# Low parts of the first 24 weight pieces on GpSimd, and a 512-column chunk in the first group

### What does this kernel compute?

```python
def hybrid_layer(x, c_act, ...):
    mod = c_act @ ada_w + ada_b
    sh_a, sc_a, gt_a, sh_m, sc_m, gt_m = jnp.split(mod[:, None, :], 6, axis=-1)
    h = rms_norm(x, norm_mix) * (1.0 + sc_a) + sh_a
    (cq, ckv, kr, fq, fk, fv, ff,
     nq, nkc, nvc, nks, nvs, nkw, nvw, ng) = jnp.split(h @ w_in, split_points, axis=-1)
    o_mla = mla_mixer(cq, ckv, kr, ...)   # compressed queries and keys, w_uq and w_ukv
    o_fox = fox_mixer(fq, fk, fv, ff, fox_b_f)
    o_nsa = nsa_mixer(nq, nkc, nvc, nks, nvs, nkw, nvw, ng, ...)
    o = jnp.concatenate([rms_norm(o_mla, g_mla), rms_norm(o_fox, g_fox), rms_norm(o_nsa, g_nsa)], axis=-1)
    x = x + gt_a * (o @ w_out)
    h = rms_norm(x, norm_mlp) * (1.0 + sc_m) + sh_m
    u = jnp.square(jax.nn.relu(h @ mlp_w1))
    return x + gt_m * (u @ mlp_w2)
```

### What does the change do?

POOL makes the low parts of the first 24 pieces, right behind its first `pow`; VectorE skips them and waits, ahead of its low part of piece 24, until all 24 are made. `vc` (512 columns) takes the place of `ckv` (320) in the first group of both layers, and `ckv` that of `vc`. With it go their accumulators, the steps of their evacuations and transpositions, the order of the two buffers for evacuated chunks, and the wait for the sine and cosine tables.

```diff
 CHUNKS = {
-    "cq": ("w_in", 0, 512, 0), "ckv": ("w_in", 512, 320, 1), "kc": ("w_in", 3268, 384, 2),
-    "vc": ("w_in", 3652, 512, 0), "uq0": ("uq", 0, 384, 1), "uq1": ("uq", 384, 384, 2),
+    "cq": ("w_in", 0, 512, 0), "ckv": ("w_in", 512, 320, 0), "kc": ("w_in", 3268, 384, 2),
+    "vc": ("w_in", 3652, 512, 1), "uq0": ("uq", 0, 384, 1), "uq1": ("uq", 384, 384, 2),
...
-    for name in ("cq", "ckv", "kc"):
+    for name in ("cq", "vc", "kc"):
         ORDER += [name] * 2
-ORDER += ["vc"] * 8 + ["uq0"] * 2 + ["uq1"] * 2
+ORDER += ["ckv"] * 8 + ["uq0"] * 2 + ["uq1"] * 2
...
-    for q, name in ((22, "cq"), (24, "ckv"), (28, "kc"), (34, "vc"), (36, "uq0"), ...
+    for q, name in ((22, "cq"), (24, "vc"), (28, "kc"), (34, "ckv"), (36, "uq0"), ...
...
-    steps = [(24, "cq0"), (25, "cq1"), (26, "ckv0"), (27, "kr"), (30, "nq7"), (31, "kcT"), (36, "vcT"), (37, "ks"),
+    steps = [(24, "cq0"), (25, "cq1"), (26, "ks"), (27, "vcT"), (30, "nq7"), (31, "kcT"), (36, "ckv0"), (37, "kr"),
...
+POOL_LO = 24
...
                 else:
                     gp.tensor_tensor(rstd[:, m:m + 1], ms[:, m:m + 1], mhalf[:, 0:1], ALU.pow).then_inc(rstd_done, 1)
+                if r == 0:
+                    for Q in range(POOL_LO):
+                        w = CHUNKS[PIECES[Q][1]][2]
+                        pool.wait_ge(hi_done, Q + 1)
+                        gp.tensor_tensor(w_lo[:, Q % RING, :, 0:w], w_raw[:, RING_NO["lo", Q] % RAW, :, 0:w],
+                                         w_hi[:, Q % RING, :, 0:w].bitcast(F32), ALU.subtract).then_inc(lo_done, 1)
...
                     elif name == "ckv":
-                        if l == 0:
-                            dve.wait_ge(trig_done, 1)
...
                     elif name == "vc":
+                        if l == 0:
+                            dve.wait_ge(trig_done, 1)
                         rope_heads(y, 256, 2).then_inc(full, 1)
...
-                    if j:
-                        dve.wait_ge(split_done, split_value(l, "kcT"))
+                    if not j:
+                        dve.wait_ge(split_done, split_value(l, "vcT"))
...
             for Q in range(ALL):
                 l, chunk, p = PIECES[Q]
-                lo(Q, CHUNKS[chunk][2] if type(chunk) is str else 512)
+                if Q == POOL_LO:
+                    dve.wait_ge(lo_done, POOL_LO)
+                if Q >= POOL_LO:
+                    lo(Q, CHUNKS[chunk][2] if type(chunk) is str else 512)
                 after(Q)
```

More of the change, by code:

```diff
@@ L194 @@
     side(F + 12, ("fill", l, "n1", 3), 0)
-    for q, name in ((22, "cq"), (24, "ckv"), (28, "kc"), (34, "vc"), (36, "uq0"), (40, "uq1"), (48, "kv0"), (54, "vs"),
+    for q, name in ((22, "cq"), (24, "vc"), (28, "kc"), (34, "ckv"), (36, "uq0"), (40, "uq1"), (48, "kv0"), (54, "vs"),
                     (56, "kv1"), (72, "vw"), (89, "nqa"), (104, "nqb"), (112, "fq"), (120, "fk"), (128, "fv")):
@@ L386 @@
 for l in range(LAYERS):
-    names = ["n1y0" if l == 0 else "n1y0a", "n1y1", "n1y2", "n1y3"] + ["cq", "ckv", "kc", "vc", "uq0", "uq1", "kv0", "vs", "kv1", "nqa", "nqb",
+    names = ["n1y0" if l == 0 else "n1y0a", "n1y1", "n1y2", "n1y3"] + ["cq", "vc", "kc", "ckv", "uq0", "uq1", "kv0", "vs", "kv1", "nqa", "nqb",
                                              "fq", "fk"]
@@ L398 @@
             y_last[slot] = (l, second)
-Y_LAST_T = {"cq": "cq1", "ckv": "kr", "kc": "kcT", "vc": "ks", "uq0": "uq0r", "uq1": "uq1r", "vs": "kw", "kv0": "k0",
+Y_LAST_T = {"cq": "cq1", "ckv": "kr", "kc": "kcT", "vc": "vcT", "uq0": "uq0r", "uq1": "uq1r", "vs": "kw", "kv0": "k0",
             "kv1": "k1", "nqa": "nqa1", "nqb": "nqb1", "fq": "fq1", "fk": "fk1"}
```

### What does the profiler show before the change?

One profiled execution on the slowest core, in us unless ns is written; L12 is line 12 of the kernel. 1 busy time (PEld: TensorE's weight loads), 2 busy tenths in 40 slices (PEclk: granted clock), 3 DMA queues, 4 the chain that ended last, 5 costly groups with the idle time before them and its releaser, 6 DMA issues.

```text
span 2470.5 us, 29668 instructions
## 1 busy us (share of the span) xinstructions
PE 2373.6 (96%) x11277; PEld 1969.3 (80%) x11277; DVE 1775.3 (72%) x2116; ACT 1203.5 (49%) x1646; POOL 23.7 (1%) x50
## 2 busy tenths in 40 slices
PE   3799999989999999999999999999999999999998
PEld 3677888768888888888878887878788888888887
DVE  7988988778777777887767788677566455555555
ACT  3256555445534434434445666455553453453453
POOL 1000000000000000000000000000000000000000
PEclk9899999999999999999999999999999999999999
DMA  9979986789889889888867788466577666666663
GB/s 368 382 242 351 314 281 210 256 292 324 286 306 308 291 317 323 304 316 300 296 228 266 264 268 281 137 213 213 180 253 256 188 186 195 185 185 197 187 188 127
DMA packets 318612, 633.91 MB, mean 257 GB/s; under 512 B 20428, under 2 KB 41352, under 8 KB 317832
## 3 DMA queue, kind: packets, MB, share of 16 engines
q1 hardware_dynamic: 314432, 625.49, 75.9%
q10 hardware_dynamic: 4040, 6.54, 0.8%
HBM read 629.85 MB, written 2.10 MB: 256 GB/s over the span
## 4 chain that ended last, share of the span: by engine, by line
PE 84%; DVE 8%; DMA 4%; issue 2%; ACT 2%; POOL 0%; SPq 0%; ACTq 0%; POOLq 0%; DVEq 0%
PE acc L1668 18%; PE acc L1670 18%; PE acc L1669 18%; PE pair L1668 7%; PE pair L1670 7%; PE pair L1669 7%; DMA arena<-in_ada_w 3%; DVE ada_acc L1137 3%; DVE w_lo L1197 2%; PE bank_T L1533 1%; PE bank_T L1578 1%; PE pair L1716 1%; PE bank_O L1533 1%; PE acc L1688 1%; PE acc L1689 1%
## 5 line engine op out<-in xcount | busy, mean ns | idle before, releaser
L1197 DVE TENSOR_TENSOR w_lo<-w_raw,w_hi 128x1024 fp32r<-128x1024 f32 (+3 forms) x828 | 981.5, 1192 | 376.7 <-ACT w_hi L732 376.0
L732 ACT ACTIVATE w_hi<-w_raw 128x1024 fp32r<-128x1024 f32 (+3 forms) x828 | 850.1, 1033 | 729.6 <-PE acc L1670 440.3
L1668 PE MATMUL acc<-w_hi,hT_hi 128*128 128x512 f32 (+3 forms) x1536 | 608.1, 396 | 24.8 <-DVE hT_lo L1311 12.7
L1670 PE MATMUL acc<-w_lo,hT_hi 128*128 128x512 f32 (+3 forms) x1536 | 589.4, 384 | 0.0
L1669 PE MATMUL acc<-w_hi,hT_lo 128*128 128x512 f32 (+3 forms) x1536 | 588.2, 383 | 0.0
L1137 DVE SCALAR_TENSOR_TENSOR ada_acc<-w_raw,silu_c,ada_acc 128x1024 f32<-128x1024 f32 x300 | 383.7, 1279 | 0.7 <-DVE small L1276 0.4
L1668 PEld LDWEIGHTS acc<-w_hi,hT_hi 128*128 128x128 f32 x1536 | 291.3, 190 | 85.3 <-DVE hT_lo L1311 15.6
L1670 PEld LDWEIGHTS acc<-w_lo,hT_hi 128*128 128x128 f32 x1536 | 290.8, 189 | 56.0
L1669 PEld LDWEIGHTS acc<-w_hi,hT_lo 128*128 128x128 f32 x1536 | 291.7, 190 | 51.6 <-issue 1.7
L1668 PE MATMUL acc<-w_hi,uT_hi 128*128 128x512 f32 (+1 forms) x720 | 283.0, 393 | 0.0
L1670 PE MATMUL acc<-w_lo,uT_hi 128*128 128x512 f32 (+1 forms) x720 | 279.6, 388 | 0.0
(11 more groups left out here) (259 smaller groups left out, 2030.2 us busy)
## 6 DMA issues: line engine op xcount, KB each, us to landing
w_raw<-in_mlp_w SPq DMA_DIRECT2D x512, 512.0 KB, 4.8
w_raw<-in_ada_w SPq DMA_DIRECT2D x320, 512.0 KB, 5.7
w_raw<-in_w_in SPq DMA_DIRECT2D x112, 512.0 KB, 5.0
arena<-in_ada_w SPq DMA_DIRECT2D x64, 512.0 KB, 11.3
w_raw<-in_w_out SPq DMA_DIRECT2D x64, 512.0 KB, 5.6
w_raw<-in_nsa_cmp_k_w SPq DMA_DIRECT2D x32, 512.0 KB, 5.3
w_raw<-in_nsa_cmp_v_w SPq DMA_DIRECT2D x32, 512.0 KB, 5.2
w_raw<-in_w_in SPq DMA_DIRECT2D x16, 388.0 KB, 4.4
```

The costliest lines, as they stand in the source:

```text
L732: a.activation(w_hi[:, Q % RING, :, 0:n], w_raw[:, i % RAW, :, 0:n], ACT.Copy).then_inc(hi_done, 1)
L1197: v.tensor_tensor(w_lo[:, Q % RING, :, 0:n], w_raw[:, RING_NO["lo", Q] % RAW, :, 0:n], w_hi[:, Q % RING, :, 0:n].bitcast(F32), ALU.subtrac ...
L1668: pe.matmul(o, st_hi[:, kt + k, tok], wh, start=first and k == 0, stop=False)
L1670: mm = pe.matmul(o, st_hi[:, kt + k, tok], wl, start=False, stop=last and k == 1)
```

### How long did it take before?

| | us |
|---|---|
| median of three runs | 2476.28 (2475.11 to 2478.31) |
| the profiled execution | 2472.75 |
| its span, first to last instruction | 2470.5 |
| busy: TensorE matmuls | 2373.6 (96%) |
| busy: VectorE | 1775.3 (72%) |
| busy: ACT | 1203.5 (49%) |
| busy: POOL | 23.7 (1%) |

### Faster or slower?

Run time went up by 1.1%.

The changed kernel takes 2502.84 us (median of 4 runs, 2502.21 to 2504.73) where the one before takes 2476.48 (2475.11 to 2478.31): a ratio of 1.0109, interval [1.0094, 1.0124], or 26.4 us. Its profiled execution took 2503.08 us (span 2501.2), that of before 2472.75, so 3.5 us of the distance between the two traces belong to the execution shown of before. The forecast was 2496, its range 2475 to 2508.

A forecast was written before the change was run, and what follows sets the result against it. DMAs were taken to bound the opening, VectorE nearly full. POOL's time added to VectorE's gave +20.7 us, less 1 behind the opening: 19.7 on the profiled 2472.75, then 3.5 to the median, 2496 us; range 2475 to 2508.

The forecast's parts named there:

- The mechanism: Opening: two-input VectorE tiles and POOL's SBUF-reading subtractions exclude each other, so POOL's 11.0 us a group adds to VectorE's time.
- rival A: Opening: POOL blocks nobody, DMAs stay the bound, added bytes cost 4.1 us; 2477 us; within 5 us: 0.20, shared.
- the four rows: Preamble rows of the earlier trace where VectorE or POOL stood still, such as a 0.20 us selection taking 1.03.
- The sum for the opening: Three groups until TensorE gets group 3: 23.9 + 11.0 + 1.0 = 35.9 us each instead of 29.0, +20.7 us.
- the 140 to 148: Sign in the profile after: columns of group 3 (ADD on `ada_A`) at 140 to 148 us instead of 125.35.
- VectorE's own time: Opening, per group without low parts: 20.5 us work, 1.2 handovers, 2.2 wait until the columns, 23.9 us.
- the 2.2 us of before: End of each opening group: transposition of `ada_acc` on TensorE, counted as a 2.2 us VectorE wait until the columns.
- POOL's price: POOL's unblocked low parts: 1.98 us for 1024 elements, 1.54 for 768, 11.0 us a group; upper bound 15.9.
- their price alone: Sign in the profile after: POOL rows reach up to 3.3 us, but their median stays near the unblocked price.
- Behind the opening: From group 3 to piece 32: TensorE has 6 us less, VectorE sets the pace, 1 us gained (4 gained, 2 lost).
- the term for the second layer: Second layer, where VectorE keeps all low parts: no change, 0, give or take 1.5 us.
- B: Opening: VectorE, not the DMAs, sets the period; groups fall to about 24 us, 2459 us; faster: 0.10, shared.

The follow-up runs named there:

- experiment 3: Changed kernel with POOL's subtraction replaced by three fills of the same place, which write but read nothing (low parts zero): 2481.46 us, one run.
- experiment 6: Changed kernel with POOL's low part of piece 23 put behind the `pow` of `cq` in POOL's own row: 2502.00 us, ratio 1.0105.
- experiment 4: Changed kernel with 40 unused matmuls of 512 columns added ahead of each of the three transpositions of `ada_acc`: 2497.12 us, ratio 1.0079.

### Why was the prediction right, and where its terms were off?

**The mechanism** is the predicted one: the six tiles stretched up to 3.4 us, POOL's rows up to 3.4, the DMAs under 384 GB/s, and experiment 3 takes it away by putting fills, which don't read, in the place of the subtractions. The range, 2475 to 2508, took in rival A too, so the time alone would not have decided; the rows do. The Trainium skill (SBUF — State Buffer, Who interferes with whom) says that a VectorE instruction with two SBUF inputs contends with a GpSimd instruction that reads SBUF, not with one that only writes it; the tiles agree with both halves, at 3.2 to 3.4 us beside a subtraction of 1024 elements and 1.284 (the median) beside the fills. Of the four rows in which the prediction saw this rule, `silu_c + 1` beside a fill isn't a case of it: one input, beside an instruction that only writes. It belongs with the `tensor_scalar` rows of the last section.

**The sum for the opening** was 35.9 us a group and +20.7; measured are 37.2 and +25.9 (columns at 151.14 instead of 125.27, behind the 140 to 148 that the prediction named as a sign). The term that was mis-sized is VectorE's own time, 23.9 us a group: it is 37.2 - 10.8 = 26.4. Of the 2.5 us that are missing 1.5 are the transposition, which I took as the 2.2 us of before. The step that failed there is that I asked what VectorE would do while TensorE worked, and not what TensorE would do while it waited: it stands still for 12 us instead of one, its clock falls, and 3.73 us pass between the last tile and the columns. The rest is busy time besides the tiles' waits, 21.2 us instead of 20.5, and handovers, 1.4 instead of 1.2: the 0.32 us that four tiles take beyond their own time are three handovers of 0.11, and not four of 0.08.

**POOL's price** was taken as 1.98 and 1.54 us, 11.0 a group, and 12 handovers of 0.08 added: 12.0. Its rows are 2.34 and 1.85, 13.1 a group. By the page that the prediction names beside it, the Trainium skill (GPSIMD Engine Reference, Performance versus the Vector engine), the estimate was 12.4, nearer. But VectorE loses only 10.8: of each 2.34 us it stands still for 1.9 to 2.1, of each 1.85 for 1.42. Nor did POOL's rows stay near their price alone, which the prediction had named as a sign: the median of all 24 is 2.83 us, since most of them wait for a tile. So VectorE's own time was 2.5 us too low and POOL's share, 12.0 instead of 10.8, 1.2 too high; that the sum came as near as 1.3 us a group is in part luck.

**The first period** is 1.45 us longer than the others. In it `scale_A` on line 1162, 0.16 us in the other groups, takes 1.67 us beside POOL's low part of piece 1; the prediction had all of POOL's work among the tiles. 3 x 1.3 + 1.45 = 5.3 us are the distance between the predicted periods (107.7) and the measured (113.0).

**Behind the opening** -1 us was forecast (bounds -4 and +2), and from the columns to piece 59 the trace has 103.52 us instead of 103.22: +0.3. The parts are as named: the exchange gives 2.4 back, and POOL's late low parts take 2.7 to 3.1. The `pow` comes 17.3 us behind the columns instead of 14.0, so 3.3 later; 3.6 was forecast. What was not foreseen is that the small operations which make the angles, and the scaling of `cq`, would stand behind POOL too, so that changing the order in POOL's row saved nothing that the time shows.

**The rest of the kernel** was forecast at nothing, and the 26.2 us by which the traces differ at piece 59 stand against 26.4 in the medians. At their end the traces differ by 30.7. Of the 4.5 us that come behind piece 59, 3.5 are as much as the execution shown of before is shorter than its median; what makes them is not shown. So the term for the second layer, 0 give or take 1.5, is neither confirmed nor refuted.

**Rivals.** A's price for the bytes was nearly right (4.1, measured +4.4 in the opening, of which 2.4 are given back by piece 59), its condition was not. B fell by experiment 3. No split of the pieces between the engines that was tried beats the kernel before beyond its interval: with 6, 12, 20 and 24 of them on POOL the times are 2476, 2485, 2497 and 2503, with none 2475, and with pieces 20 to 23 alone 2478. Other splits were not tried.

### What carries over to other kernels?

Before work goes from a full engine to an idle one, ask whether the two read SBUF at the same time, and look for rows in which they do: here POOL took low parts off VectorE that would have been 16 x 1.22 + 8 x 0.95 = 27 us there, and made VectorE stand still for 32 us in the tiles alone (108.8 instead of 77.0 us). Look at small collisions in the trace of before (a 0.20 us selection that took 1.03), for they last as long as what is left of the instruction that they ran into. And when one engine's period grows, look at what the others do in the added time: an engine that stands still longer may come back at a lower clock, and a queue that runs ahead pays part of the loss.

### What did the hardware show that I had not expected?

VectorE's operations with a single input and 64 elements, 0.20 us alone, took 2.26, 2.33 and 1.76 us beside POOL's subtractions (the rows in experiment 6). Beside POOL's fills, which leave the two-input tiles alone, they were stretched too, up to the length of one fill, as VectorE's timeline in experiment 3 shows:

```profile
135.54 0.99 DVE L1114 TENSOR_SCALAR rope_a<-sin 128x64 f32<-128x64 f32 x1
136.57 0.55 DVE L1115 TENSOR_SCALAR rope_a<-rope_a 128x64 f32<-128x64 f32 x1
137.15 0.91 DVE L1116 TENSOR_SCALAR rope_a<-rope_a 128x64 f32<-128x64 f32 x1
138.09 0.23 DVE L1119 SCALAR_TENSOR_TENSOR cos<-rope_a,sin 128x64 f32<-128x64 f32 x1
```

So which of VectorE's instructions POOL holds up depends on what POOL does: its subtractions, which read and write, hold up two-input and `tensor_scalar` instructions, its fills here the `tensor_scalar` ones alone. That forty matmuls a group which compute nothing make a kernel 5.7 us faster (experiment 4) was expected in kind, but at 4.
